# Two-block network on one core: the output projection's first chunk interleaved with the latent attention's steps, all scores on one pair of PSUM banks

### What does this kernel compute?

```python
def _dense_attention(q, k, v, scale):        # per block of 128 queries, 4 blocks
    s = jnp.einsum('bqhgd,bkhd->bhgqk', qi, k).astype(jnp.float32) * scale
    p = jax.nn.softmax(s, axis=-1)
    return jnp.einsum('bhgqk,bkhd->bqhgd', p.astype(v.dtype), v)

def _token_mixers(...):                      # once per layer, two layers
    ...
    o_a = _mixer_window(a, sink, slopes[:WIN_HEADS])       # "win"
    o_b = _mixer_mla(b, ...)                               # "mla", the latent attention, 4 heads of 96
    o_c = _mixer_axial(c, ax_q_norm, ax_k_norm)            # "ax"
    o_d = _mixer_diff(d, diff_lambda, ...)                 # "diff"
    return jnp.concatenate([o_a, o_b, o_c, o_d], axis=-1) @ w_out
```

### What was edited?

The scores of every step use banks 2 and 3, so those of step s wait for the exponentials of step s-1 (after a biased step, for its maxima, which have taken the scores out of the banks). Banks 0 and 1 are free for the output projection from the last eviction on, and parts 0 to 6 of it move to steps 33, 34, 35, 36, 38, 40 and 42, each behind the scores of its step and ahead of `values` and `turn`. Part 7 stays after the loop.

```diff
+OUT_AT = {33: 0, 34: 1, 35: 2, 36: 3, 38: 4, 40: 5, 42: 6}
...
 def score_banks(s):
-    return 0 if STEPS[s][0] == "mla" and s % 2 == 0 else 2
+    return 2
...
                 def scores(s):
                     kind, p, qt, e = STEPS[s]
-                    if kind == "mla" and s >= 34:
-                        q("exp_done", NS, s - 1)
-                    elif kind == "mla":
-                        q("max_ready", NS, 32)
-                    elif s >= 1:
+                    if s >= 1:
                         q("max_ready" if STEPS[s - 1][0] in BIASED else "exp_done", NS, s)
...
                     if k == 0:
                         for m in range(2):
                             wait_half(c0 + 10, m)
-                        q("exp_done", NS, NS - 1)
+                        q("evicted", EVICTS, EVICTS)
...
-                    else:
-                        for k in ((0, 1), (2, 3), (4, 5), (6,))[u - NS]:
-                            out_part(k)
+                    if u in OUT_AT:
+                        out_part(OUT_AT[u])
                     if u - 4 in LAST:
                         values(LAST.index(u - 4))
                     if u - 2 in LAST:
                         turn(LAST.index(u - 2))
```

### What did one profiled run look like?

One profiled execution on the slowest core, in us unless ns is written; L12 is line 12 of the kernel. 1 busy time (PEld: TensorE's weight loads), 2 busy tenths in 40 slices (PEclk: granted clock), 3 DMA queues, 4 the chain that ended last, 5 costly groups with the idle time before them and its releaser, 6 DMA issues.

```text
span 3489.1 us, 46959 instructions
## 1 busy us (share of the span) xinstructions
PE 3355.1 (96%) x17468; PEld 2769.9 (79%) x17468; DVE 1800.8 (52%) x2556; ACT 1408.1 (40%) x2151; POOL 12.7 (0%) x13
## 2 busy tenths in 40 slices
PE   7999999999999999999998999999999999899997
PEld 6898888888888888888865778888888866588886
DVE  6573566538766534333586553335333567663335
ACT  5323344326544324232466442224222456542224
POOL 0000000001000000000000000000000000000000
PEclk9999999999999999999999999999999999999998
DMA  3201232322232222223210122232223211022233
GB/s 131 67 31 37 80 103 96 99 95 94 77 103 96 96 93 97 96 98 96 79 43 32 43 79 96 98 98 85 97 97 101 76 55 45 24 74 96 96 99 102
DMA packets 87432, 287.82 MB, mean 82 GB/s; under 512 B 9712, under 2 KB 11760, under 8 KB 86768
## 3 DMA queue, kind: packets, MB, share of 16 engines
q1 hardware_dynamic: 87136, 284.03, 24.6%
q0 software_dynamic: 144, 1.71, 0.1%
HBM read 283.61 MB, written 2.10 MB: 82 GB/s over the span
## 4 chain that ended last, share of the span: by engine, by line
PE 84%; DVE 9%; ACT 3%; issue 3%; DMA 1%; DVEq 0%; ACTq 0%; SPq 0%
PE gb L580 25%; PE gb L582 24%; PE gb L581 24%; PE gb L1250 2%; DVE wl L2036 1%; PE pm L1263 1%; PE pm L1283 1%; DMA wst<-in_weights 1%; DVE rinv L2066 1%; DVE h L2052 1%; DVE work_a L2669 1%; ACT wh L1411 1%; PE gb L1172 0%; DVE xl L2090 0%; DVE sq L2720 0%
## 5 line engine op out<-in xcount | busy, mean ns | idle before, releaser
L580 PE MATMUL gb<-xh,wh 128*128 128x512 f32 (+1 forms) x3168 | 1194.1, 377 | 54.3 <-DVE xl L2090 28.7
L582 PE MATMUL gb<-xh,wl 128*128 128x512 f32 (+1 forms) x3168 | 1171.7, 370 | 0.0
L581 PE MATMUL gb<-xl,wh 128*128 128x512 f32 (+1 forms) x3168 | 1171.4, 370 | 0.0
L2036 DVE TENSOR_TENSOR wl<-wst,wh 128x1024 fp32r<-128x1024 f32 (+2 forms) x584 | 643.6, 1115 | 445.5 <-ACT wh L1411 439.8
L1411 ACT CAST wh<-wst 128x1024 fp32r<-128x1024 f32 (+2 forms) x584 | 552.3, 960 | 603.3 <-DMA wst<-in_weights 603.2
L580 PEld LDWEIGHTS gb<-xh,wh 128*128 128x128 f32 x3168 | 608.6, 192 | 190.8 <-issue 56.2
L581 PEld LDWEIGHTS gb<-xl,wh 128*128 128x128 f32 x3168 | 608.9, 192 | 99.1 <-issue 4.9
L582 PEld LDWEIGHTS gb<-xh,wl 128*128 128x128 f32 x3168 | 608.1, 192 | 98.9
L580 PE MATMUL gb<-hid,wh 128*128 128x512 f32 (+2 forms) x1276 | 470.7, 369 | 2.0 <-DVE wl L2036 1.2
L582 PE MATMUL gb<-hid,wl 128*128 128x512 f32 (+2 forms) x1276 | 466.9, 366 | 0.0
L581 PE MATMUL gb<-hid,wh 128*128 128x512 f32 (+2 forms) x1276 | 466.9, 366 | 0.0
(11 more groups left out here) (401 smaller groups left out, 2975.2 us busy)
## 6 DMA issues: line engine op xcount, KB each, us to landing
wst<-in_weights SPq DMA_DIRECT2D x408, 512.0 KB, 3.3
wst<-in_weights SPq DMA_DIRECT2D x86, 384.0 KB, 2.9
wst<-in_weights SPq DMA_DIRECT2D x84, 320.0 KB, 3.0
h<-in_x_t SPq DMA_DIRECT2D x2, 1024.0 KB, 6.3
out_t<-h SPq DMA_DIRECT2D x8, 256.0 KB, 2.3
tab<-in_first SPq DMA_DIRECT2D x1, 1984.0 KB, 15.2
tab<-in_second POOLq DMA_DIRECT2D x1, 1666.0 KB, 7.6
wst<-in_weights SPq DMA_DIRECT2D x6, 256.0 KB, 2.9
```

Source lines behind the costliest of these rows:

```text
L580: pe.matmul(dst, w_hi, x_hi, start=start, stop=False)
L581: pe.matmul(dst, w_hi, x_lo, start=False, stop=False)
L582: return pe.matmul(dst, w_lo, x_hi, start=False, stop=stop)
L2036: dve.tensor_tensor(wl[:, s, m, a], wst[:, s, m, a], f32(wh[:, s, m, a]), ALU.subtract).then_inc(lo_split, 1)
```

### How long did it take before?

| | |
|---|---|
| time, median of 3 runs | 3489.61 us (3485.17 to 3496.29) |
| profiled execution, own time | 3490.86 us |
| its span in the trace | 3489.1 us, granted clock 0.983 |
| TensorE matmul (PE) busy | 3355.1 us, 96% of the span |
| VectorE (DVE) busy | 1800.8 us, 52% |
| ScalarE (ACT) busy | 1408.1 us, 40% |
| chain that ended last | PE 84%, DVE 9%, ACT 3%, issue 3%, DMA 1% |
| mla scores, latent stretch of layer 0 | first at 1921.66 us, last at 1948.22 us |
| mla scores, latent stretch of layer 1 | first at 3000.28 us, last at 3026.84 us |

### What was predicted before the run?

TensorE was taken as the bound in the settled latent steps; per layer 2.1 + 0.9 - 0.7 = 2.3 us, with a few tenths 2.5, so 5 us for both layers, giving 3494.5 us, range 3488 to 3501.

### Faster or slower?

The edit hardly moved the run time (+0.32%).

The changed kernel takes 3500.25 us (median of 9 runs, 3492.91 to 3505.75) against 3489.92 us for the kernel before in the same comparison: ratio 1.0032, 95% interval 1.0017 to 1.0046. A second series of 10 runs gave 3499.09 against 3491.38 us, ratio 1.0034 (1.0017 to 1.0050). It is slower by some 0.3%.

The account below looks back on a forecast made before the run.

Parts of the forecast that it names:

- TensorE is the bound there: Settled latent steps: scores every 3.77 us fill TensorE without a gap; the change removes no work, can save only idle time.
- a loop of 4.7 us: Latent steps: scores, maxima, exponentials, next scores take some 4.7 us, hidden where a part makes 5.2 us of TensorE work.
- 0.9 was forecast: Step 37, which has no part: grows from 3.77 to about 4.7 us, 0.9 us per layer.
- the strongest way to slower: ScalarE copies and VectorE normalisation stretch the loop over 6 us; seven steps lose about 1 us more per layer; near 3508.
- the wait costs its length alone: Step 33's scores start when step 32's exponentials end, at 3006.73 and not 3004.68: 2.1 us later per layer.
- a closed gap of 0.7: Step 33: the TensorE gap of 0.72 us closes because the projection part covers it.
- The sum: Per layer 2.1 + 0.9 - 0.7 = 2.3 us, 2.5 with near-equal steps; 5 us for both layers.
- no change: Whole kernel: 0.14% slower, within the 0.3% measure; chance within 0.3% 0.86, slower 0.10, faster 0.04.

### Why the prediction failed: the wait was seen, the clock behind it was not

The main cause of the slowdown: with one pair of banks the scores of step 33 wait for the exponentials of step 32, TensorE idles 1.95 us, and it then multiplies step 33 at about half its clock. With a smaller wait in step 37 this makes the latent stretch of each layer about 5 us longer (53.06 and 52.43 us for 47.91 and 47.90), 9.7 us together, against 10.3 us (6 to 16 by the interval) measured on the whole kernel.

Point by point:

- **That TensorE is the bound there and the change can only save idle time: right.** Parts multiplied earlier took nothing off the path. In steps 34, 35, 36 and 38 the changed kernel takes the old step plus 1.4 us for its part, within 0.14 us.
- **That scores, maxima and exponentials make a loop of 4.7 us, hidden where a part fills the step: right.** Step 37, without a part, went from 3.77 to 4.68 us (0.9 was forecast). With all parts put back behind the last step, each step waited, and the kernel took 3514.6 us against 3489.2.
- **That the strongest way to slower was a loop stretched to 6 us in every step, near 3508 us: did not happen.** Steps with a part stayed within 5.3 us behind step 33.
- **That the wait costs its length alone, so that steps 32 and 33 take 2.1 us more, less a closed gap of 0.7, thus 1.4 us in each layer: this is the step that failed.** They cost 4.1 us in layer 0 and 3.5 in layer 1. Step 32 went from 4.40 to 6.63 and 6.88 us, 2.2 and 2.5 more, near the forecast. But step 33 took 7.15 and 6.27 us, where its old length of 3.87 with a part of 1.4 makes 5.3 (4.55 with the gap closed): its scores took 3.78 and 3.32 us for 1.88. The granted clock in the first 5.6 us of that step of layer 0 was 0.52. The sum priced idle time by its length and took the following matmuls at the full clock; it had no term for the clock. In the two layers together step 33 took 4.3 us more than its forecast, which is most of the 4.7 us by which the stretches exceed the 5 us of the sum.
- **The total: 3494.5 us, no change, was forecast; 3500.25 us was measured**, within the range given (3488 to 3501) but near its upper end, and the interval of the ratio, 1.0017 to 1.0046, leaves out no change. Of the 9.7 us in the two latent stretches, steps 32 and 33 are 7.6, step 37 is 1.8, and 0.3 is spread over the others. That these 9.7 us lie so close to the 10.3 us of the whole kernel is partly luck, since lengths outside the stretches differ by several us between two traces of one kernel.

Two runs show the wait as the cause rather than the parts. The kernel before, given only this one wait, with no part moved, lengthens its latent stretch by 3.5 us in each layer, with scores of 3.3 us behind the wait, and takes 3501.7 us against 3489.2. The changed kernel with the scores of step 32 alone put back into the other banks, so that the wait is gone, has them at 1.88 us again and takes 3495.0 us against 3489.2. The 4.0 us that its stretches still have over before are, for the most part, 0.9 us in step 37 and 0.7 us in which step 34's scores wait, in each layer, and, in layer 1, 0.4 us in step 32. Giving step 37 a part as well won nothing, because the part came from step 40, where 1.31 us of waiting for ScalarE opened (3495.5 us against 3489.2).

The clock rises and falls ahead of the latent steps too: the same instructions from the first axial to the first latent scores took 96.35, 98.05 or 102.18 us in traces of the kernel before. Its runs spread from 3477 to 3503 us, and the spread goes with the clock: the shortest run had a mean granted clock of 0.985, the longest of 0.978. It also hides the change in the first two traces, 3489.1 and 3492.2 us: ahead of anything that the change touches, the changed kernel reached the first scores of layer 0's attention after 1713.3 us, 27.3 us of them at half clock, and the kernel before after 1722.2 us, 44.4 us of them at half clock. The Trainium skill, page "TensorE: Matmul & The Clock Gate", section "What's actually happening", states that the gate has two levels, half and full, and that the window over which it judges is free-running and not reset by the start of a kernel, so that the point of a change varies from run to run. That the same stretch took three different lengths, 96.35, 98.05 and 102.18 us, agrees with it.

What stays open: the kernel with the one wait alone rose by 12.5 us (interval 8 to 19), 5 us more than its stretches show, and the kernels without the wait by 6, some 2 us more. The granted clocks of the runs show where to look. Averaged over its ten runs the kernel with the one wait had 0.9786, and before 0.9824 over 27 runs; if work at half clock takes twice as long, as the slowest scores behind the wait did (3.78 us for 1.88), 0.0038 of 3500 us is 13 us lost, an estimate that covers the whole rise. The scores behind its two waits account for 2.8 us of that, so by this estimate most of the rise is time at half clock outside the latent stretches. The changed kernel had 0.979 too, and the two kernels without the wait 0.981. Why a kernel with the wait is granted less outside its stretch is not shown.

### What carries over to other kernels?

Taking a second pair of PSUM banks from a pipeline turns a hidden loop (multiply, reduce, exponentiate) into a wait in every step that has no other TensorE work: count the steps, first and last included, that the filler does not reach. Price a new TensorE wait as its length and, where it stands behind another gap, as here 1.95 us behind 1.41, add the next matmuls at the half clock: that cost 1.4 to 1.9 us more on one step's scores, in all eight stretches with these two gaps. Behind the lone 0.75 us ahead of step 38 the clock stayed full, and step 37 grew by 0.9 us. Where the clock makes runs spread by 20 us, compare the length of the changed stretch in the traces, not the spans.

### What was not expected of the hardware?

Two gaps in one step, of 1.95 us and, ahead of it, 1.41 (1.25 in layer 0 of the changed kernel and of the kernel with the parts behind step 39), with 3.4 to 3.6 us of matmuls in the step's 6.6 to 6.9 us, were followed by the half clock in all eight layer stretches of the four traces that have this step (two of the changed kernel, one of the kernel before with the one wait, one of the kernel with the parts behind step 39). Steps with a single gap of 0.72 to 1.41 us, as in the kernel before, were not, in the latent stretches traced here; nor were those of the kernel with the parts behind step 39 that wait 0.6 to 1.4 us each, one behind the other.

One condition was not varied. In all eight, part of the stretch ahead, from the first axial to the first latent scores, also ran at half clock (granted clock 0.90 to 0.95 over it). This alone does not do it: in five stretches without the wait it was 0.90 to 0.95 as well, and the latent steps kept the full clock (1.00). But no trace shows the wait behind a stretch at the full clock throughout.
